# Order of the first pair's chunks, a bank for the last turn's output transposes, and the entry of two output projections

**Trace summary.** One profiled execution on the slowest core, in us unless ns is written; L12 is line 12 of the kernel. 1 busy time (PEld: TensorE's weight loads), 2 busy tenths in 40 slices (PEclk: granted clock), 3 DMA queues, 4 the chain that ended last, 5 costly groups with the idle time before them and its releaser, 6 DMA issues.

```text
span 1522.5 us, 18985 instructions
## 1 busy us (share of the span) xinstructions
PE 1444.0 (95%) x7234; PEld 1188.0 (78%) x7243; DVE 886.9 (58%) x1540; ACT 584.0 (38%) x1003; POOL 136.5 (9%) x218
## 2 busy tenths in 40 slices
PE   6999899997899999999999999888799999999998
PEld 5888788886788878887887877676579888887886
DVE  5557687684168777763556675766256644443223
ACT  6333343443353334332115454455243333333112
POOL 1010001000021111110113000010021000000000
PEclk9799999896999999999999999999799999999999
DMA  9364334230026655553652212111015433333231
GB/s 313 124 195 145 95 109 126 83 111 14 15 77 200 199 174 178 182 179 97 199 174 61 61 56 59 55 55 56 28 56 153 138 97 97 97 97 90 91 96 69
DMA packets 176787, 171.40 MB, mean 113 GB/s; under 512 B 5205, under 2 KB 153030, under 8 KB 176710
## 3 DMA queue, kind: packets, MB, share of 16 engines
q1 hardware_dynamic: 162352, 119.59, 26.2%
q0 software_dynamic: 13824, 50.34, 10.2%
q10 hardware_dynamic: 534, 0.41, 0.1%
HBM read 168.22 MB, written 2.10 MB: 112 GB/s over the span
## 4 chain that ended last, share of the span: by engine, by line
PE 80%; issue 12%; DVE 5%; POOL 1%; ACT 1%; DMA 0%; SPq 0%; POOLq 0%; ACTq 0%; DVEq 0%
PE ps L553 21%; PE ps L485 14%; PE ps L487 14%; PE ps L486 14%; PE ps L701 5%; PE ps L804 3%; PE ps L770 2%; PE ps L528 2%; PE ps L680 1%; PE ps L539 1%; PE ps L603 1%; POOL small L2027 1%; PE ps L547 0%; PE ps L937 0%; DVE hlo L1442 0%
## 5 line engine op out<-in xcount | busy, mean ns | idle before, releaser
L1374 DVE TENSOR_TENSOR wlo<-raw,whi 128x1024 fp32r<-128x1024 f32 x204 | 249.0, 1222 | 285.5 <-ACT whi L965 285.4
L485 PE MATMUL ps<-hhi,whi 128*128 128x512 f32 (+1 forms) x1016 | 395.7, 390 | 3.5 <-DVE hlo L1442 3.5
L487 PE MATMUL ps<-hhi,wlo 128*128 128x512 f32 (+1 forms) x1016 | 387.5, 381 | 0.0
L486 PE MATMUL ps<-hlo,whi 128*128 128x512 f32 (+1 forms) x1016 | 385.6, 380 | 0.0
L965 ACT ACTIVATE whi<-raw 128x1024 fp32r<-128x1024 f32 x204 | 214.1, 1051 | 275.5 <-PE ps L553 197.2
L485 PEld LDWEIGHTS ps<-hhi,whi 128*128 128x128 f32 x1016 | 191.9, 189 | 40.1 <-issue 5.4
L487 PEld LDWEIGHTS ps<-hhi,wlo 128*128 128x128 f32 x1016 | 191.5, 188 | 38.1
L486 PEld LDWEIGHTS ps<-hlo,whi 128*128 128x128 f32 x1016 | 191.9, 189 | 36.5 <-issue 1.0
L1492 DVE SCALAR_TENSOR_TENSOR macc<-mraw,csil,macc 128x256 f32<-128x256 f32 x294 | 142.2, 484 | 10.1 <-DMA mraw<-in_mod_ffn_w_dram 0.9
L553 PE MATMUL ps<-whi,ghi 128*128 128x512 f32 x352 | 110.7, 395 | 2.0 <-issue 2.0
L553 PE MATMUL ps<-wlo,ghi 128*128 128x512 f32 x352 | 110.4, 394 | 0.0
(11 more groups left out here) (223 smaller groups left out, 2039.5 us busy)
## 6 DMA issues: line engine op xcount, KB each, us to landing
mraw<-in_mod_ffn_w_dram POOLq DMA_DIRECT2D x48, 512.0 KB, 4.0
raw<-in_ffn_w_gate_dram SPq DMA_DIRECT2D x44, 512.0 KB, 3.8
raw<-in_ffn_w_up_dram SPq DMA_DIRECT2D x44, 512.0 KB, 3.8
raw<-in_ffn_w_down_dram SPq DMA_DIRECT2D x44, 512.0 KB, 3.6
raw<-in_a_w_qkv_dram SPq DMA_DIRECT2D x36, 512.0 KB, 3.7
mraw<-in_mod_mix_w_dram POOLq DMA_DIRECT2D x32, 512.0 KB, 3.9
mstart<-in_mod_mix_w_dram SPq DMA_DIRECT2D x8, 1024.0 KB, 12.3
mraw<-in_kv_mod_w_dram POOLq DMA_DIRECT2D x16, 512.0 KB, 3.9
```

What stands on the lines that cost most here:

```text
L485: pe.matmul(out_, whi[:, slot, cols], rhs_hi, start=first, stop=False)
L486: pe.matmul(out_, whi[:, slot, cols], rhs_lo, start=False, stop=False)
L487: return pe.matmul(out_, wlo[:, slot, cols], rhs_hi, start=False, stop=last)
L1374: dve.tensor_tensor(wlo[:, slot, :], raw[:, slot, :], head, ALU.subtract).then_inc(*at.here(lo_ready, ahead))
```

**Old kernel.**

| what | before |
|---|---|
| time, median of 3 runs | 1525.46 us (1522.84 to 1529.31) |
| the profiled execution: time, span | 1524.3 us, 1522.5 us |
| PE busy | 1444.0 us (95%) |
| DVE busy | 886.9 us (58%) |
| ACT busy | 584.0 us (38%) |
| mean granted TensorE clock, share of full speed | 0.963 |
| chain that ended last: PE, issue, DVE | 80%, 12%, 5% |
| first pair's six chunks on TensorE | from about 124 to 157 us |
| last turn, first scores to first product of the output projection | 343.97 to 398.14 us |

**Computes.**

```python
qkv = (h @ w_qkv).reshape(B, S, 3, 3, 8, 64)      # group, q/k/v, head
for g, (window, dil) in enumerate(((128, 1), (512, 4), (2048, 16))):
    q = rope(qkv[:, :, g, 0]); k = rope(qkv[:, :, g, 1])
    o, lse = dilated_window_attention(q, k, qkv[:, :, g, 2], window, dil)
mixed = sum(softmax(lses)[g] * o[g])
y = mixed.reshape(B, S, 512) @ w_o                # output projection of layer 0
x = x + gate * rms_norm(y, norm_post_mix)         # then the gated ConvFFN
# layer 1: differential attention over shared k, v (8 heads), y = o @ w_o (1024 x 1024), ConvFFN
```

**Change tried.** The chunks of the first pair are loaded, multiplied and rotated right after the value chunks of group 0, ahead of the eight value chunks of the groups 1 and 2; the sums of the modulation halves are spread over the steps anew, as many as before. Group 1's first two value banks wait for the rotation to have read them. In the last turn the outputs' transposes go to bank 1, which has signals of its own (o_turned, o_split) and is read by ScalarE and VectorE at the end of a step; the scores run two units ahead, and there are 8 keep_warm matmuls in place of 20. In both output projections the first products (those of pair 0, or of the heads 0 and 1, for the first two token tiles) stand ahead of the transposes of the last pair or head and of the spreads. Not shown below: ScalarE's loop over the value chunks moves in the same way, and the two new signals are declared; the table of the halves (V_HALVES) goes from (0, 0, 1, 1, 1, 1, 1, 2, 1, 1, 1, 2) to (0, 0, 1, 1, 1, 1, 2, 2, 1, 1, 2, 0).

```diff
@@ -435,12 +437,16 @@
                 load_values(0, n)
+            def load_pair(pair):
+                for g, w in KINDS:
+                    load(columns(a_w_qkv[0][:, (g * 3 + w) * A_INNER:(g * 3 + w + 1) * A_INNER], pair * P))
+
+            load_pair(0)
             for g in (1, 2):
...
                     load_values(g, n)
-            for pair in range(PAIRS):
-                for g, w in KINDS:
-                    load(columns(a_w_qkv[0][:, (g * 3 + w) * A_INNER:(g * 3 + w + 1) * A_INNER], pair * P))
+            for pair in range(1, PAIRS):
+                load_pair(pair)
             load_rows(a_w_o[0], PAIRS)
...
@@ -604,26 +610,33 @@
-            def token_stage(hi, lo, kt, diags=None, gated=False, norms=True):
+            def token_stage(hi, lo, kt, diags=None, gated=False, norms=True, turn_last=None, lead=1):
...
-                pe.wait_ge(*at.done(t_free, -2))
-                pe.wait_ge(*at.done(t_free, -1))
+                def spreads():
+
+                    if turn_last is not None:
+                        turn_last()
+                    for diag in diags or ():
+                        spread_gain(diag)
+                    pe.wait_ge(*at.done(t_free, -2))
+                    pe.wait_ge(*at.done(t_free, -1))
+
                 for b in range(3):
                     pe.wait_ge(*at.done(acc_free, -1 - b))
+                for k in range(lead):
+                    operands(k, k)
+                    for t in (0, 1):
+                        token_products(hi, lo, (at.n["chunk"] + k) % 3, t, k, k == 0, False)
+                spreads()
                 for k in range(kt - 3):
-                    operands(k)
-                    for t in range(NT):
-                        if k == 0 and t == 2 and diags is not None:
-
-                            for diag in diags:
-                                spread_gain(diag)
-                            pe.wait_ge(*at.done(t_free, -2))
-                            pe.wait_ge(*at.done(t_free, -1))
+                    if k >= lead:
+                        operands(k)
+                    for t in range(2 if k < lead else 0, NT):
                         mm = token_products(hi, lo, at.at("chunk", 3), t, k, k == 0, False)
...
@@ -695,6 +708,8 @@
                         pe.wait_ge(*at.done(v_out, t - NT))
+                        if g == 1 and t < 2:
+                            pe.wait_ge(*at.done(pair_free, t - 2))
                     for k in (2 * c, 2 * c + 1):
...
@@ -725,13 +740,6 @@
             at.passed("h", DT)
-            for g in (1, 2):
-                for c in range(DT // 2):
-                    values_chunk(g, c)
-                    if (g, c) in ((1, 2), (2, 2)):
-                        pair_columns(2 * g - 2, 2)
-
-
             def part(half):
...
@@ -806,7 +811,11 @@
-                    turn_tiles([oA[:, n, t, :] for t in range(NT)])
+                    pe.wait_ge(*at.done(o_split, -1))
+                    for t in range(NT):
+                        ins = pe.transpose(ps[:, 1, tile_cols(t)], oA[:, n, t, :], identf[:])
+                    ins.then_inc(*at.here(o_turned))
+                    at.passed("ojob")
...
@@ -830,35 +839,46 @@
                     scores_pair(0)
+                    turn_o(0)
+                    scores_pair(1)
                     for p in range(CLASSES):
-                        if p < CLASSES - 1:
-                            scores_pair(p + 1)
-                            turn_o(p)
-                        else:
-                            pair_columns(14, 2)
-                        keep_warm(2, ps[:, 0, :])
+                        keep_warm(1, ps[:, 0, :])
                         turn_prob(p, 0)
                         if p:
-                            values(p - 1, 1, -4 if p < 3 else -5)
-                        keep_warm(2, ps[:, 0, :])
+                            values(p - 1, 1, -5 if p == 3 else -4)
+                        else:
+                            keep_warm(2, ps[:, 0, :])
                         turn_prob(p, 1)
+                        if p < CLASSES - 2:
+                            scores_pair(p + 2)
                         values(p, 0, -4)
+                        if p < CLASSES - 2:
+                            turn_o(p + 1)
+                        elif p == CLASSES - 2:
+                            pair_columns(14, 2)
                     keep_warm(2, ps[:, 0, :])
...
                 at.passed("punit", CLASSES)
-                if not proj:
-                    keep_warm(2, ps[:, 0, :])
-                    pe.wait_ge(*at.done(o_out, -1))
-                    turn_o(PAIRS - 1)
             first_pair()
+            for g in (1, 2):
+                for c in range(DT // 2):
+                    values_chunk(g, c)
+                    if (g, c) in ((1, 2), (2, 1), (2, 3)):
+                        pair_columns({(1, 2): 0, (2, 1): 2, (2, 3): 4}[g, c], 2)
+            pe.wait_ge(*at.done(v_out, -1))
             for pair in range(PAIRS):
...
                 pe.wait_ge(*at.done(pair_free, -1 - b))
-            token_stage(ohi, olo, PAIRS, (tmp[:, 2, :], tmp[:, 3, :]))
+
+            def turn_last_of_a():
+                pe.wait_ge(*at.done(o_out, -1))
+                turn_tiles([oA[:, PAIRS - 1, t, :] for t in range(NT)])
+
+            token_stage(ohi, olo, PAIRS, (tmp[:, 2, :], tmp[:, 3, :]), turn_last=turn_last_of_a)
...
@@ -946,9 +966,12 @@
             head_body(True, False, True)
-            pe.wait_ge(*at.done(o_normed, -1))
-            turn_tiles([osb1[:, t, :] for t in range(NT)])
-            token_stage(ohi1, olo1, HEADS_B, (tmp[:, 0, :], tmp[:, 1, :]))
+
+            def turn_last_of_b():
+                pe.wait_ge(*at.done(o_normed, -1))
+                turn_tiles([osb1[:, t, :] for t in range(NT)])
+
+            token_stage(ohi1, olo1, HEADS_B, (tmp[:, 0, :], tmp[:, 1, :]), turn_last=turn_last_of_b, lead=2)
             ffn(4, False)
...
@@ -1220,19 +1237,22 @@
                     for p in range(CLASSES):
+                        read_prob(0)
                         if p < CLASSES - 1:
-                            read_head_of_o(classed_o(ohi, p), True)
-                        else:
-                            at.passed("tjob")
-                        read_prob(0)
+                            exp(p + 1, 0)
                         if p:
                             normalised(p - 1, 1)
-                        if p < CLASSES - 1:
-                            exp(p + 1, 0)
                         read_prob(1)
...
                         normalised(p, 0)
+                        if p < CLASSES - 1:
+                            act.wait_ge(*at.done(o_turned))
+                            act.activation(classed_o(ohi, p), classed(ps[:, 1, :]), ACT.Copy).then_inc(*at.here(s_chain))
+                            at.passed("schain")
+                            at.passed("ojob")
+                        if p == CLASSES - 2:
+                            at.passed("tjob")
                     normalised(3, 1)
...
@@ -1670,12 +1694,15 @@
-            for step in range(1, 3 * DT // 2):
+            def values_chunk(step):
+
                 rest_of_chunk()
                 mod_halves(V_HALVES[step])
-                if step == 8:
-                    pair_columns(0, 2)
-            pair_columns(2, 2)
+                if step in (7, 10):
+                    pair_columns(0 if step == 7 else 2, 2)
+
+            for step in range(1, 4):
+                values_chunk(step)
...
@@ -1740,23 +1764,28 @@
                     maxima(0)
+                    maxima(1)
                     for p in range(CLASSES):
-                        if p < CLASSES - 1:
-                            maxima(p + 1)
                         inverses(p)
...
                             mod_halves(1)
+                        at.passed("tjob", 4)
+                        if p < CLASSES - 2:
+                            maxima(p + 2)
                         if p < CLASSES - 1:
-                            rest_of_o(p)
-                        else:
+                            rest_of_o(p, ps[:, 1, :]).then_inc(*at.here(o_split))
+                            at.passed("ojob")
+                        if p == CLASSES - 2:
                             pair_columns(14, 2)
-                        at.passed("tjob", 4)
                 at.passed("unit", 2 * CLASSES)
...
                 if not proj:
-                    rest_of_o(PAIRS - 1)
+                    job_read(rest_of_o(PAIRS - 1, job_ready()))
             first_pair()
+            for step in range(4, 12):
+                values_chunk(step)
+            pair_columns(4, 2)
             for pair in range(PAIRS):
```

More of the change, by code:

```diff
@@ L318, in yoco_trunk @@
         qk_rests = signal("qk_rests", "gsplit")
+        o_turned = signal("o_turned", "ojob")
+        o_split = signal("o_split", "ojob")
         table_natural = signal("table_natural", "table_natural")
@@ L376, in yoco_trunk @@
         VECS, TABLES, ROWS = 6, 7, 6
```

(16 more changed lines are left out.)

**Predicted.** TensorE was taken to bound the kernel, with the change acting where it idles or runs slow. The terms 6.5 + 12 + 1.5 = 20 us came off 1525.5 us, giving 1506 us, between 1498 and 1515 us.

**Effect.** Change in run time: -0.38%.

Over 12 runs the kernel after took 1518.68 us (median, 1512.46 to 1523.91), the kernel before 1523.49 us (12 runs, 1521.38 to 1529.31). The ratio is 0.9962, with a 95% interval of 0.9945 to 0.9980: 5.8 us faster by the ratio (4.8 us by the two medians), between 3 and 8 us, against 20 us forecast. The profiled execution of the kernel after had a span of 1519.1 us and took 1520.9 us, so it is one of the slower half of its runs.

What follows compares the result with a forecast made beforehand.

Steps and rivals of the forecast that it cites:

- The last turn: Last turn of the attention: waits for the output's remainder go, fillers go, denser work raises the clock; 12 us expected.
- the three waits of 2.10, 2.23 and 1.57 us: Last turn: TensorE waits for the output's remainder before turning the next probabilities; with an own bank these go, 5.9 us together.
- denser work brings the clock back earlier: Last turn, slow at 0.50 clock: denser work restores the clock earlier, priced at 3 to 4 us out of at most 10.
- The fillers: Last turn: 12 of 20 filler matmuls go with the waits, some 3 us.
- The first pair: Start of attention: the 4.71 us wait for the last rotated query's remainder goes, rotation shaded by eight value chunks; 6.5 us.
- The mis-sized term: First pair, behind the gap at 0.50 clock: 161.94 to about 167 us holds some 2.4 us more than full-speed matmuls would.
- The entries of the output projections: Both output projections: early products fill the gaps, a wait of about 3 us opens ahead of the spreads; 1.5 us together.
- the two old gaps: Entry of the output projections: gaps of 2.57 and 1.68 us, to be filled by products of pair 0 and heads 0 and 1.
- Half speed throughout: Low case of the range, set by the last turn's clock: half speed throughout leaves about 10 us of gain.
- full speed: High case of the range, set by the last turn's clock: full speed gives a gain of about 28 us.
- The way to the other side: Last turn stays at 0.50, new waits at spreads and score banks drop the clock, giving back 15 us and more; 1527 us.

**Why the prediction was wrong.**

**The main cause.** The change was forecast at 20 us and brought 5.8 us. Most of the expected gain of the last turn was lost to a wait that moved, and to the clock that fell behind it. The last turn's transposes of finished outputs have a bank of their own, but only one, and TensorE's next transposes wait at once until ScalarE and VectorE have emptied it. Twice TensorE stood 2.51 us, and behind the first of the two it ran at a granted clock of 0.50 to 0.53 for thirty us in the profiled execution (1.2 GHz in place of 2.4). With those transposes one place later in TensorE's order, and nothing else changed, the kernel took 1504.8 us in place of 1518.7 us. That this is near the forecast of 1506 us is in part luck, since the other two parts missed in opposite directions. With the transposes left where they were and ten fillers (matmuls that compute nothing) in each gap it took 1511.5 us, so about half of that difference is given back by keeping TensorE busy alone.

**The last turn, forecast at 12 us: the step that failed.** The prediction said that with a bank of their own the three waits of 2.10, 2.23 and 1.57 us go, 5.9 us together. They went from the probabilities' transposes and came back ahead of the outputs' transposes, 5.0 us together. I had looked at who shares the bank, and not at when the bank is free again: the copy stands in ScalarE's program behind a normalisation that waits for TensorE's own value products, and the chain from there (0.32 us normalisation, 0.96 us copy, 1.06 us subtraction) ends in TensorE's next instruction. The step behind it, that denser work brings the clock back earlier (3 to 4 us), did not come either: the mean granted clock from 340 to 410 us was 0.76 before and 0.63 after. Where the gaps did go, with the transposes one place later, it was 0.88, and the stretch from the first scores to the first product behind the spreads took 48.1 us, in place of 65.2 us after and 61.3 us before. Of the 17.1 us against the kernel after only 4.2 us are waits; the 13.1 us against the kernel before are about what had been forecast for this stretch. Alone on the kernel before, the last turn's part was worth 4.3 us.

**The fillers, forecast at 3 us within those 12.** With ten of the twelve fillers that the change removed put back, the kernel took 1520.7 us, a ratio of 0.9976 to before against 0.9962 without them. The sign is the forecast one and the size, 2 us, is within the noise.

**The first pair, forecast at 6.5 us.** The mechanism was right, and the size too large. The 4.71 us wait became one of 0.84 us, and the first scores began 4.1 us earlier. Alone the part was worth 3.7 us. The mis-sized term is the clock's, 2.4 us in the forecast, of which nothing was left: from these scores to the last turn's first scores the kernel after took 182.6 us, before 182.0 us. TensorE fell to half speed near 159 us even without the long gap, and the kernel after has a dip between 200 and 240 us (granted clock 0.93 and 0.90) where before had 1.00.

**The entries of the output projections, forecast at 1.5 us.** The waits were sized well (about 3 us forecast, 3.24 and 2.56 us measured), and their sum too low: alone the part was worth 5.6 us, between 3.7 and 7.6. The 1.5 us are near the two old gaps less one wait of 3 us (4.25 less 3), but two waits opened, 5.8 us together, and still there was a gain. In layer 1 the stretch with the new wait is as long as the old one with its gaps (14.07 and 14.08 us), with 12 more products, 2.8 us, done in it, and at a higher clock. Of the 5.4 us that the profiled execution shows, 2.6 us lie in stretches that the edit left alone; what the reordering is worth without the clock was not settled.

**The sum.** I added terms that do not add. The three parts alone gained 13.6 us together, and the whole change 5.8 us, although the waits on the output's remainder in the last turn are the same with and without the other two parts. The 12 runs of the kernel after go in step with their mean granted clock, from 1512.5 us at 0.970 to 1523.9 us at 0.959, which is more scatter than before had (1521.4 to 1529.3). In the profiled executions the last turn and the entry took 65.2 us in the whole change and 58.5 us with the last turn's part alone, 6.7 us of the 7.8 us that are missing, so most of them lie there, and they are clock. The two waits of 2.51 us are not its only cause. Three profiled kernels have them, and their mean granted clock from 340 to 410 us was 0.63 (the whole change), 0.73 (ten fillers put back elsewhere) and 0.76 (the last turn's part alone), no more than the 0.76 before; in the two kernels in which TensorE hardly stood idle there (some 0.4 us each time) it was 0.83 and 0.88. Why the whole falls more deeply than the last turn's part alone stays open; no run changed what lies ahead of the turn alone.

**The range.** Half speed throughout was given as a gain of 10 us, full speed as 28 us. The bound from below took the waits as gone, and so it was no bound. The way to the other side that the prediction named had the turn staying at half speed, and that came for the thirty us behind the first wait. What it named as the reason, new waits ahead of the spreads and at the score banks, was not it: from 400 to 410 us, with the wait of 3.24 us, the clock was 1.00, behind the wait in layer 1 it was 0.57 for only some 4 us, and the long fall came behind a wait on the new bank.

Two places of the Trainium skill bear on this. The Trainium skill's page "TensorE: Matmul & The Clock Gate", section "A second HAM failure mode: psum-queue depth-cycling", tells of a kernel in which TensorE idles briefly between groups of matmuls while it cycles through PSUM banks, often enough for the clock to go up and down. The traces here agree in part: the waits on one bank were 2.51 us each, and filling them with matmuls moved the clock of the ten us behind the first from 0.53 to 1.00. But with the last turn's part alone the clock was back at 1.00 by 368 us, 4 us behind the same wait. The Trainium skill's page "Perfetto Trace Analysis", section "Optimization Strategy", says to find the gaps on the most-contended engine, the semaphore behind each, and how to make that dependency start sooner; here the instruction behind the old gap and the new one is the same, VectorE's subtraction that makes the output's remainder, though the change gave it a semaphore of its own.

**What to carry to other kernels.**

When a buffer of its own is to take a wait away, write down for its next use who empties it, behind which instruction of that engine's program, and whether that one waits for the engine that is to be freed: with one buffer and the refill issued at once, the wait only moves. Issue the refill where the emptying is over, not where the data is ready; one place later was worth 10.7 us here. And in a stretch in which the clock changes between its two levels, run each part alone and together before adding them, and give the whole a range as wide as the clock's part.

**What was not expected of the hardware.**

- Matmuls that compute nothing, put into a wait without shortening it, made the kernel faster: two gaps of 2.51 us with ten fillers each, ratio 0.9924 against 0.9962. The same kind of fillers ahead of the probabilities' transposes, with the two gaps left open, did not (0.9976).
- TensorE was busy and at half speed all the same: from 380 to 390 us the kernel after shows it busy for all 10.00 us at 0.50, with 128x64 value products and 128x128 transposes for the most part. The clock was back at full speed only from about 398 us on.
- One and the same wait of 2.51 us was followed by some 37 us at half speed in one kernel (with a second such wait among them) and by some 4 us in another (the last turn's part alone).
- Twelve executions of one program differed by 11.5 us, in step with a mean granted clock between 0.959 and 0.970.
